# Block 0's experts: from weights as the stationary operand to tokens as the stationary operand

## The edit

Block 0's experts now go through `experts_by_rows` too. For the 32 context tokens each chunk of weights gets eight more matmuls, unsplit float32: the 32 tokens are the stationary operand in each of four column groups of TensorE, and each group gets its own quarter (256 columns) of the weight rows. The sums of the context are thus 128 x 256 in one PSUM bank, and the context's gather, its scatter and its multiplier `g2_ctx` work on quarters of rows. In the experts' ring a raw place is now free when TensorE has used the chunk (block 0), or when its rest is made (block 1, as before). The rows of a weight chunk are dealt out as `(k p)` instead of `(p k)`, so that the transposes read whole blocks of 128 columns, and they go through one PSUM bank, a bank at a time between the chunks. The strips are dealt out anew: ten ahead of block 0's second norm, six in its choice, six in block 1's first norm, two in its choice. The row `g2` is spread within the choice. The router has its weights stationary and the tokens moving, and turns its sums at the end. In `window_stage` the root is taken tile by tile, the strips are put between other window sums, and `decay` comes last.

```diff
+            by_expert = st.enter_context(nc.sbuf_tensor(f"{name}_by_expert", [EXPERTS, tiles * P], F32))
+            by_expert_sum = st.enter_context(nc.psum_tensor(f"{name}_by_expert_sum", [P, 3 * BANK], F32))
+            by_expert_ready = core.sem(f"{name}_by_expert_ready")
         if beside:
             beside.allocate(st)
-        strip_of = {2 * j + 1: j for j in range(len(beside.numbers))} if beside else {}
+        strip_of = {j + 1: j for j in range(beside.count)} if beside else {}
...
                     sp.dma_start(dst, src).then_inc(extra_landed, 16)
-                if prefetch:
+                if beside:
+                    for j in range(beside.count):
+                        beside.load(sp, j)
+                if prefetch and not router:
                     prefetch(sp)
                 if router:
                     for e, stream in pairs(nc.sync, streams):
@@ -475,6 +467,8 @@
                             sp.dma_start(out[:, ds(e * 2 + (i - T_LAT * stream), 1), :], h[i][:].unsqueeze(1))\
                               .then_inc(stored[i], 16)
                         sp.dma_start(seed[stream][:, ds(e * 2 - T_LAT * stream, 2), :], x[:, ds(e * 2, 2), :]).then_inc(seeded, 16)
...
                         nc.scalar.activation(ht[i][:, 0:4, :], turned[2 * i][:], ACT.Copy).then_inc(out_lo, 1)
+                        if known:
+                            act.wait_ge(turned_hi, e * 2 + (i + 1))
+                            nc.scalar.activation(ht[i][:, 4:8, :], turned[2 * i + 1][:], ACT.Copy).then_inc(out_hi, 1)
                     elif split:
...
+                    nc.scalar.activation(by_expert[:], by_expert_sum[0:EXPERTS, 0:tiles * P], ACT.Copy).then_inc(by_expert_ready, 1)
...
                 def copy_hi(e, stream, i):
                     t = e * 2 + i
+                    if router and known:
+                        return
...
-                        last = nc.tensor.matmul(logits[:, (e * 2 + i) * EXPERTS:(e * 2 + i + 1) * EXPERTS], ht[i][:, k, :],
-                                                w_router[:, k, :], start=k == 0, stop=k == KC - 1)
+                        last = nc.tensor.matmul(by_expert_sum[0:EXPERTS, ds((e * 2 + i) * P, P)], w_router[:, k, :],
+                                                ht[i][:, k, :], start=k == 0, stop=k == KC - 1)
                     last.then_inc(routed, 1)
...
+                    pe.wait_ge(by_expert_ready, 1)
+                    for t in range(tiles):
+                        nc.tensor.transpose(logits[:, t * EXPERTS:(t + 1) * EXPERTS], by_expert[:, t * P:(t + 1) * P],
+                                            core.ident[0:EXPERTS, 0:EXPERTS])
...
+                if streams == 2:
+                    for of in (best, where):
+                        nc.vector.tensor_copy(of[32:48, SLOTS_CTX:].rearrange("p (q s) -> p q s", s=SLOTS_CTX),
+                                              of[32:48, 0:SLOTS_CTX].unsqueeze(1).to_broadcast([EXPERTS, GROUPS - 1, SLOTS_CTX]))\
+                          .then_inc(listed, 1)
+                    dve.wait_ge(listed, 2)
                 nc.vector.tensor_copy(values[:, 0, :], best[:]).then_inc(listed, 1)
                 nc.vector.tensor_copy(values[:, 1, :], best[:, ::-1]).then_inc(listed, 1)
...
-                    nc.vector.tensor_copy(core.index_t[:, 32:48], lists[:, 1, 32:48]).then_inc(placed, 1)
-                if beside:
-                    for n in range(len(beside.parts)):
-                        beside.finish(dve, n)
+                    nc.vector.tensor_scalar(core.index_t[:, 32:48], lists[:, 1, 32:48], 1.0 * GROUPS, quarter[:], ALU.mult,
+                                            ALU.add).then_inc(placed, 1)
...
+                beside.wait_ready(pool, 1)
+                for s in range(streams):
+                    wait(pool, spread_made, s)
+                    nc.gpsimd.tensor_tensor(diag[:], core.ident[:].unsqueeze(1).to_broadcast([P, KC, P]),
+                                            core.mod_col(block, 5, s).unsqueeze(2).to_broadcast([P, KC, P]), ALU.mult)\
+                      .then_inc(diag_made, 1)
             @blk.scalar
...
-                        beside.copy_out(act, j)
+                for j in range(beside.count):
+                    beside.copy_out(act, j)
+                act.wait_ge(spread_made, 1)
+                nc.scalar.activation(g2[:, 0, :], spread[:].rearrange("p n m -> p (n m)"), ACT.Copy).then_inc(row_made, 1)
+                if streams == 2:
+                    act.wait_ge(spread_made, 2)
+                    for q in range(GROUPS):
+                        rows, first = slice(GROUP_ROWS * q, GROUP_ROWS * (q + 1)), BANK // 2 * (q % 2)
+                        nc.scalar.activation(g2_ctx[rows, :], spread[rows, q // 2, first:first + BANK // 2], ACT.Copy)
...
+                for j in range(beside.count):
+                    beside.product(pe, j)
+                    beside.turn(pe, j, finished=1 if j == 2 else 0)
+                for s in range(streams):
+                    pe.wait_ge(diag_made, s + 1)
+                    wait(pe, row_made, s)
+                    for n in range(2):
+                        last = nc.tensor.matmul(spread[:, n, :], core.ones[:],
+                                                diag[:, 4 * n:4 * n + 4, :].rearrange("p k m -> p (k m)"), start=True, stop=True)
+                    last.then_inc(spread_made, 1)
+                pe.wait_ge(listed, 2 * streams + 2)
                 for n, of in enumerate((values, places)):
                     for way in range(2):
                         last = nc.tensor.transpose(out[:, n, 48 * way:48 * way + 48], of[:, way, :], core.ident[0:48, 0:48])
...
+def row_chunk(io, block, s, e):
+    w = io[("moe_w_gate", "moe_w_up", "moe_w_down")[s // 4]][block]
+    return w.rearrange("e (k p) f -> p e k f", p=P)[:, ds(e, 1), 2 * (s % 4):2 * (s % 4) + 2, :]
...
-def row_chunk(io, block, s, e):
-    w = io[("moe_w_gate", "moe_w_up", "moe_w_down")[s // 4]][block]
-    return w.rearrange("e (p k) f -> p e k f", p=P)[:, ds(e, 1), 2 * (s % 4):2 * (s % 4) + 2, :]
...
+    PLACES = 6
+    def __init__(self, core, stack, block):
+        self.core = core
+        self.raw = core.raw + [stack.enter_context(core.nc.sbuf_tensor(f"row{block}_raw{i}", [P, CHUNK], F32, side="right"))
+                               for i in range(self.PLACES - RING)]
+        self.landed = [stack.enter_context(core.nc.semaphore(f"row{block}_landed{i}")) for i in range(self.PLACES)]
+    def load(self, sp, block, at, s, e_of=0, e=0, freed=None):
+        if not (isinstance(e, int) and at < self.PLACES):
+            sp.wait_ge(freed, e * EXP_CHUNKS + (at - self.PLACES + 1))
+        place = at % self.PLACES
+        sp.dma_start(self.raw[place][:].rearrange("p (e k f) -> p e k f", e=1, k=2),
+                     row_chunk(self.core.io, block, s, e_of)).then_inc(self.landed[place], 16)
+    def wait_landed(self, eng, at, e=0):
+        eng.wait_ge(self.landed[at % self.PLACES], e * (16 * EXP_CHUNKS // self.PLACES) + 16 * (at // self.PLACES + 1))
...
+        freed = used if context else lo_done
+        bank = turned[:, 0, :].rearrange("p (k m) -> p k m", k=4)
+        bank_ctx = turned[:, 0, 0:2 * P].rearrange("p (m q s) -> p m q s", m=2, q=GROUPS)
...
+                quarters = "t (q d) -> (t q) d"
                 def gather(e):
-                    wait(pool, x_turned, 2 * e)
+                    wait(pool, x_turned, TURNS * e)
                     index = core.index_t[0:P, e:e + 1]
                     nc.gpsimd.indirect_dma_start(xg[:], None, core.h_lat, bass.IndirectOffsetOnAxis(ap=index, axis=0))\
                       .then_inc(gathered, 16)
+                    if context:
+                        index = core.index_t[0:P, 32 + e:33 + e]
+                        nc.gpsimd.indirect_dma_start(xg_ctx[:], None, core.h_ctx.rearrange(quarters, q=GROUPS),
+                                                     bass.IndirectOffsetOnAxis(ap=index, axis=0)).then_inc(gathered_ctx, 16)
                 def scatter(e):
+                    if context:
+                        pool.wait_ge(y_ctx_ready, e + 1)
+                        wait(pool, scattered_ctx, 16 * e)
+                        index = core.index_t[0:P, 32 + e:33 + e]
+                        nc.gpsimd.indirect_dma_start(x_ctx.rearrange(quarters, q=GROUPS),
+                                                     bass.IndirectOffsetOnAxis(ap=index, axis=0), y_ctx[:], None,
+                                                     compute_op=ALU.add).then_inc(scattered_ctx, 16)
                     pool.wait_ge(y_ready, 2 * e + 2)
                     wait(pool, scattered, 16 * e)
                     index = core.index_t[0:P, e:e + 1]
...
                     pool.wait_ge(y_ready, 2 * e + 2)
                     wait(pool, scattered, 16 * e)
                     index = core.index_t[0:P, e:e + 1]
@@ -1178,30 +940,48 @@
                         gather(e + 3)
...
```

(150 more changed lines are left out.)

549 lines of the change are left out of this document (162 added, 387 removed).

## The program it belongs to

```python
def expert_choice_ffn(h, w_router, w_gate, w_up, w_down):
    b, n, d = h.shape
    cap = CAPACITY_FACTOR * n // N_EXPERTS
    aff = jax.nn.softmax((h @ w_router).astype(jnp.float32), axis=-1)
    gates, idx = lax.top_k(jnp.swapaxes(aff, 1, 2), cap)
    xs = jax.vmap(lambda hb, ib: hb[ib])(h, idx)
    a = jnp.einsum('becd,edf->becf', xs, w_gate)
    up = jnp.einsum('becd,edf->becf', xs, w_up)
    y = jnp.einsum('becf,efd->becd', jax.nn.silu(a) * up, w_down) * gates.astype(h.dtype)[..., None]
    return jax.vmap(lambda ib, yb: jnp.zeros((n, d), yb.dtype).at[ib.reshape(-1)].add(yb.reshape(-1, d)))(idx, y)

def reference(...):
    ...
    for i in range(DEPTH):
        ...
        mod_l = (silu_c @ mod_w[i] + mod_b[i])[:, None, :]
        mod_c = (silu_cc @ mod_w[i] + mod_b[i])[None, None, :]
        sh1_l, sc1_l, g1_l, sh2_l, sc2_l, g2_l = jnp.split(mod_l, 6, axis=-1)
        ...
        x = x + g1_l * o_l
        x = x + g2_l * expert_choice_ffn(modulate(x, sh2_l, sc2_l), moe_router[i], ...)
        if not last:
            xc = xc + g1_c * o_c
            xc = xc + g2_c * expert_choice_ffn(modulate(xc, sh2_c, sc2_c), moe_router[i], ...)
    return rms_norm(x, final_gain)
```

## Where the time went without the edit

| what | value |
|---|---|
| time, median of 3 runs | 2348.54 us (2347.22 to 2355.66) |
| profiled execution: own time | 2354.11 us |
| profiled execution: span | 2352.5 us |
| TensorE busy | 2056.2 us (87%) |
| VectorE busy | 1690.9 us (72%) |
| ScalarE busy | 1249.6 us (53%) |
| GpSimd busy | 296.0 us (13%) |
| HBM read and written | 511.78 MB and 46.14 MB, 237 GB/s over the span |
| first gather of block 0's experts, first of block 1's | at 272.78 us, at 1746.77 us |

### Its profile

One profiled execution on the slowest core, in us unless ns is written; L12 is line 12 of the kernel. 1 busy time (PEld: TensorE's weight loads), 2 busy tenths in 40 slices (PEclk: granted clock), 3 DMA queues, 4 the chain that ended last, 5 costly groups with the idle time before them and its releaser, 6 DMA issues. The chain is left out here.

```text
span 2352.5 us, 30954 instructions
## 1 busy us (share of the span) xinstructions
PE 2056.2 (87%) x11362; PEld 1727.1 (73%) x11362; DVE 1690.9 (72%) x1983; ACT 1249.6 (53%) x1255; POOL 296.0 (13%) x127
## 2 busy tenths in 40 slices
PE   5978699999999999999459999569829999999993
PEld 4656399998888999998347777457718888888882
DVE  2354788888877888888256777642588999999993
ACT  3221255555555555555257676520327777777772
POOL 0000012222222222220000101100000111011010
PEclk9986699999999999999669999879559999999997
DMA  8657978888887778886511112030359999999994
GB/s 303 214 190 273 353 232 264 273 271 265 262 263 252 256 255 263 272 272 203 152 30 36 45 50 94 9 152 1 146 197 374 390 385 407 396 391 392 405 353 161
DMA packets 253108, 558.77 MB, mean 238 GB/s; under 512 B 12063, under 2 KB 164855, under 8 KB 228471
## 3 DMA queue, kind: packets, MB, share of 16 engines
q1 hardware_dynamic: 236919, 507.62, 59.7%
q0 software_dynamic: 11904, 41.95, 6.8%
q10 hardware_dynamic: 4224, 8.39, 1.1%
HBM read 511.78 MB, written 46.14 MB: 237 GB/s over the span
## 5 line engine op out<-in xcount | busy, mean ns | idle before, releaser
L898 PE MATMUL moe_gu<-moe_x,moe_w_hi 128*128 128x320 f32 x2048 | 526.7, 343 | 0.9 <-DVE moe_x L996 0.9
L989 DVE TENSOR_TENSOR moe_w_lo<-raw,moe_w_hi 128x2048 fp32r<-128x2048 f32 x192 | 437.7, 2288 | 66.9 <-ACT moe_w_hi L943 66.9
L898 PE MATMUL moe_gu<-moe_x,moe_w_lo 128*128 128x160 f32 x2048 | 452.3, 241 | 0.0
L898 PEld LDWEIGHTS moe_gu<-moe_x,moe_w_lo 128*128 128x128 f32 x2048 | 380.1, 191 | 0.6
L898 PEld LDWEIGHTS moe_gu<-moe_x,moe_w_hi 128*128 128x128 f32 x2048 | 368.6, 189 | 2.5 <-DVE moe_x L996 1.1
L943 ACT ACTIVATE moe_w_hi<-raw 128x2048 fp32r<-128x2048 f32 x192 | 364.7, 1909 | 4.8 <-PEq L105 4.8
L1285 DVE TENSOR_TENSOR moe_w_lo<-raw,moe_w_hi 128x2048 fp32r<-128x2048 f32 x128 | 289.6, 2286 | 19.7 <-ACT moe_w_hi L1245 19.5
L1245 ACT ACTIVATE moe_w_hi<-raw 128x2048 fp32r<-128x2048 f32 x128 | 245.4, 1919 | 95.8 <-PEq L105 40.0
L916 PE MATMUL moe_y_sum<-moe_w_hi,moe_h 128*128 128x512 f32 x512 | 201.6, 394 | 0.0
L860 POOL DMA_INDIRECT x_lat<-moe_y,index_t x16 | 89.1, 5568 | 664.7 <-DVE moe_y_ctx L1030 664.7
L1285 DVE TENSOR_TENSOR moe_w_lo<-row_raw,moe_w_hi 128x2048 fp32r<-128x2048 f32 x64 | 146.4, 2290 | 27.3 <-ACT moe_w_hi L1245 27.2
(11 more groups left out here) (270 smaller groups left out, 4078.3 us busy)
## 6 DMA issues: line engine op xcount, KB each, us to landing
raw<-in_moe_w_up SPq DMA_DIRECT2D x126, 1024.0 KB, 7.3
raw<-in_moe_w_gate SPq DMA_DIRECT2D x98, 1024.0 KB, 6.9
raw<-in_moe_w_down SPq DMA_DIRECT2D x96, 1024.0 KB, 6.9
raw<-in_mod_w SPq DMA_DIRECT2D x40, 1024.0 KB, 7.0
row_raw<-in_moe_w_down SPq DMA_DIRECT2D x32, 1024.0 KB, 7.0
row_raw<-in_moe_w_gate SPq DMA_DIRECT2D x30, 1024.0 KB, 8.0
raw<-in_mod_w ACTq DMA_DIRECT2D x8, 1024.0 KB, 8.6
raw<-in_lru_w_in SPq DMA_DIRECT2D x8, 1024.0 KB, 9.5
```

Of the source, the lines that this page charges most:

```text
L898: last = nc.tensor.matmul(out[:, 0:cols * slots], w[at][:, col:col + P], x[:, k, 0:cols, :], start=k == 0 and n == 0, stop=k == KC - 1 and ...
L989: nc.vector.tensor_tensor(w_lo[s % PLACES][:], core.raw[(first + s) % RING][:], w_hi[s % PLACES][:].bitcast(F32), ALU.subtract).then_inc(c ...
```

## Timing with the edit

Change in run time: +4.9%.

The changed kernel takes 2469.95 us (median of 4 runs, 2460.4 to 2476.21) against 2351.26 us before (median of 4): a ratio of 1.0486, with a 95% interval of 1.0453 to 1.0518. It is slower, where 2256 us, a gain, was forecast. The profiled execution took 2469.76 us, its span is 2467.8 us.

The account below looks back on a forecast made before the run. TensorE was taken to set the pace in block 0's expert stage. From 2348.5 us, 76 us came off for its experts and a net 16 us around them, giving about 2256 us, range 2190 to 2335 us.

Parts of the forecast that it names:

- the 48.2 us forecast: Block 0's experts: 34.49 us as in block 1, plus 13.2 us context chunks and about 0.5 us transposes, 4.8 us less each.
- VectorE, ScalarE and DMA stay below that pitch, since block 1 runs all of them at 34.49 us: Block 0's experts: these three would not limit the 48.2 us an expert, as block 1 runs them at 34.49 us.
- The context's matmuls in four column groups: Block 0's experts: eight fp32 matmuls a chunk, groups side by side, estimated 1.1 us a chunk, 13.2 us for twelve.
- The way to the slower side that was named: Block 0's chunks: sixteen token loads not hidden, 2.1 us a chunk, 60 us an expert, about 2447 us; slower overall had 0.09.
- shorter row spreading before block 0's experts: Before block 0's experts: 20 us less before the choice, 6 us less from two fewer strips earlier and shorter row spreading.
- Block 1's first norm: Block 1's first norm: about 8 us more, as six strips are loaded ahead of the next weights.
- From the recurrence to block 1's first gather: The stretch holding block 1's choice: about 2 us more was expected in that choice.
- Block 1's experts were to keep their pace: Block 1's expert stage: no change from its 34.49 us an expert.
- instead of 76: Block 0's expert stage: 4.8 us less for each of 16 experts, 76 us gained.
- instead of 10: After block 0's experts: about 8 us more in block 1's first norm and about 2 us more in its choice.
- the 92 us forecast: Whole kernel: the total gain, 76 us in block 0's experts and net about 16 us around them.

## Looking back

### Why the prediction was wrong

The main cause: in block 0's new expert stage a raw weight place (a buffer into which a chunk of weights is loaded) is freed only after TensorE has used the chunk, because the context's matmuls read it, while ScalarE and VectorE split chunks four steps ahead in a ring of six places. So only about two chunks of TensorE's time lie between the request for a chunk and the moment at which ScalarE stands before it, and with the SiLU, the turned blocks and the hidden products behind it in the same queue, TensorE waits. An expert took 61.07 us instead of the 48.2 us forecast and the 52.98 us before. With the split three chunks ahead instead of four, and nothing else changed, the kernel took 2312.86 us instead of 2469.95; with the places freed by the split, the context reading the rounded weights (which leaves their rest out of its sums), it took 2304.59 us. The same late freeing put on block 1, which has no context, raised its experts from 34.56 to 49.5 us and the kernel to 2669.39 us.

Point by point:

- "VectorE, ScalarE and DMA stay below that pitch, since block 1 runs all of them at 34.49 us" is the step that failed. It took block 1's pace for theirs. Their busy times do lie below the pitch (ScalarE 262 us of 600, VectorE 319, DMA a share of 0.70), but they did not keep the pace. The step left out what the diff says, that the condition under which a place is loaded anew is another one in block 0 than in the block taken as the model. A stage's pitch is also bounded by its chains: use, request, the split 7.7 us later when the chunk has landed, then the small work behind the split. The last link is the engine's program order. The Trainium skill, in TensorE: Matmul & The Clock Gate, section "Architectural detail: the array is 16× 32×32, not 1× 128×128", says that ScalarE and VectorE take their queue strictly first in, first out. By that rule the trace agrees: the SiLU, 0.36 us long and ready at 617.8 us, started at 623.60, directly behind the split of a chunk that landed late.
- The context's matmuls in four column groups: 1.1 us for a chunk was forecast. The column groups do run side by side: sixteen records of 256 columns take 1.07 us, 0.067 us each, less than the 0.107 us of one pass of 256 columns at 2.4 GHz. On the whole array the float32 matmuls of 512 columns that spread the rows start 0.43 us apart at full clock, so sixteen of 256 columns one after another would take about 3.4 us, an estimate from that distance. The Trainium skill, in TensorEngine Tiling (Array Packing), section "Performance Considerations", has a fourfold tiling for 32 stationary columns, and the trace agrees, with a gain of a little over three by that estimate. But the change of shape costs something on both sides: from the last weight matmul to the context's first record it is 0.32 us, and between the first two weight matmuls behind them 0.34, instead of 0.23. So a chunk takes 3.99 us, against 2.72 for twelve matmuls at block 1's distance of 0.227: the context costs 1.27 us a chunk. With the waits gone an expert takes 49.59 us, 1.4 us over the forecast, or 22 us for sixteen. The sign of this term was right: that is 3.4 us less than before.
- The way to the slower side that was named, in which sixteen loads of tokens cost 2.1 us a chunk on TensorE, was not the one that happened: where nothing was waited for, the sixteen loads took 0.59 us and the matmuls with them 1.07 us. That this way gave 60 us an expert and 2447 us, close to the 61.07 and 2469.95 us measured, is chance.
- Fewer strips (the parts in which the modulation is computed beside other stages) and shorter row spreading before block 0's experts: 26 us less was forecast, 31.2 us measured.
- Block 1's first norm: 8 us more was forecast, 34.7 us measured. This term was mis-sized. Six strips were put into it, and the trace shows a cadence of one token tile with one strip every 10 us, where a tile took 4.8 us before and takes 4.8 us again here once the strips are done: six times the difference is 31 us. ScalarE does the tile's squares, waits for the strip's products (4.6 us), copies them out, and only then squares the next tile, while TensorE waits for that tile. The granted clock is low there, 0.56, but it was 0.52 before, so it is not what is new. The forecast had counted the transfers alone. No run took the strips out, so this is read from the trace:

```profile
1275.89 0.60 ACT L260 ACTIVATE mod_row<-mod_rows 128x512 f32<-128x512 f32 x1 [4.59 <-PE mod_rows L253]
1276.39 1.05 ACT L484 ACTIVATE norm1a_squares<-x1a 128x1024 f32<-128x1024 f32 x1
...
1285.90 0.60 ACT L260 ACTIVATE mod_row<-mod_rows 128x512 f32<-128x512 f32 x1 [4.64 <-PE mod_rows L253]
1286.39 1.05 ACT L484 ACTIVATE norm1a_squares<-x1a 128x1024 f32<-128x1024 f32 x1
```

- From the recurrence to block 1's first gather 16.9 us were gained where 2 us more was forecast; the tile-wise work of block 1's second norm now takes VectorE 22 us from first to last tile instead of 29 us. What gained the rest was not tested.
- Block 1's experts were to keep their pace, and do: 34.56 us against 34.49, with 7.0 us more in all up to the end, 5.8 of it before the first scatter; what makes that was not tested.

The waits are the larger part of the miss of 214 us. Between the changed kernel and the one whose places are freed by the split, block 0's expert stage goes from 989.5 to 822.3 us, 167 us, and the kernel from 2469.95 to 2304.59, 165 us. An expert loses 11.5 us: in the changed kernel TensorE idles for 7.9 us of its 61.07, and is busy for 53.2 instead of 49.59, as it runs at the lower clock for a while behind such waits. What is left above the 2256 us forecast comes, by the spans of before and of that kernel, from these terms: the expert stage is 45.5 us shorter than before instead of 76 (22 us of that by the pitch, the rest at the stage's two ends), from its end to block 1's first gather it is 20.6 us more instead of 10, and block 1's experts take 6.4 us more instead of none, while the start gains 5.9 us more than forecast. That makes 41.6 us. It is also what the spans give: 2352.5 us before, less the 92 us forecast, is 2260.5, and that kernel's span is 2302.1.

### What to carry to other kernels

When a consumer is added to a buffer in a ring, ask what frees the buffer now, and count the steps from that moment to the first engine that waits for the reload; a reload that takes 7.7 us needs them even where DMA has a share of only 0.70. On an engine that works in program order, short work which another engine waits for must not stand behind a chunk that may not have landed: splitting three chunks ahead instead of four gave 157 us back here. And when a stage is costed from its likeness in another block, compare the semaphores they wait for, not only the busy times.

### What the runs showed of the hardware that was not expected

- A wait costs more than its length: after 3.23 us of idling the context's sixteen records took 1.93 us instead of 1.07, and the distance of weight matmuls went 0.60, 0.42, 0.31 and then back to 0.23 us. The granted clock was 0.50 for those 3 us and 1.00 before and after them. Over an expert this makes 3.6 us beside 7.9 us of idling.
- Changing between the whole array and column groups costs about 0.2 us for every group of context matmuls: a distance of 0.32 us ahead of them and one of 0.34 us behind them, instead of 0.23.
- Splitting fewer chunks ahead was no worse: with the split two chunks ahead an expert took 49.53 us (one run), as good as the 49.59 us with earlier freeing, although one split takes 1.9 us on ScalarE and 2.3 us on VectorE and a chunk 3.99 us on TensorE.
